# Requests of the first columns and weights moved from SyncE's to ScalarE's queue, and eight matmuls of ones behind the first k step

**Trace summary.** One profiled execution on the slowest core, in us unless ns is written; L12 is line 12 of the kernel. 1 busy time (PEld: TensorE's weight loads), 2 busy tenths in 40 slices (PEclk: granted clock), 3 DMA queues, 4 the chain that ended last, 5 costly groups with the idle time before them and its releaser, 6 DMA issues.

```text
span 468.6 us, 7861 instructions; the slowest of 8 cores (465.9 to 468.6 us)
## 1 busy us (share of the span) xinstructions
PE 456.5 (97%) x2933; PEld 343.0 (73%) x2933; DVE 288.8 (62%) x597; ACT 255.7 (55%) x651; POOL 144.5 (31%) x139
## 2 busy tenths in 40 slices
PE   6999999999999999999999999999999999999996
PEld 6675755789888889998898899888887775333432
DVE  2745676268959987885987788588768743100000
ACT  3836338844784595578468648846856652021111
POOL 1612039144631743373184246317200200000000
PEclk9899999999999999999999999999999999999999
DMA  7966998992311111121111111010509969999990
GB/s 191 350 215 220 336 308 308 326 339 96 115 46 41 50 46 45 47 91 46 41 50 46 45 46 45 2 29 17 180 2 284 320 218 305 327 345 343 341 322 23
DMA packets 10485, 76.72 MB, mean 164 GB/s; under 512 B 1168, under 2 KB 1616, under 8 KB 6992
## 3 DMA queue, kind: packets, MB, share of 16 engines
q1 hardware_dynamic: 10368, 76.18, 49.2%
q10 hardware_dynamic: 80, 0.03, 0.0%
HBM read 75.92 MB, written 0.29 MB: 163 GB/s over the span
## 4 chain that ended last, share of the span: by engine, by line
PE 88%; DMA 6%; DVE 3%; ACT 1%; issue 1%; SPq 1%; DVEq 0%; ACTq 0%
PE bank L708 27%; PE bank L966 9%; PE bank L1107 8%; PE bank L955 8%; DMA big<-in_wide_tiles 4%; PE bank L1128 4%; PE bank L767 3%; PE bank L993 3%; PE bank L880 3%; PE bank L887 2%; DMA xt<-in_x_tiles 2%; PE bank L859 2%; PE bank L752 2%; PE bank L723 2%; PE bank L779 2%; PE bank L979 2%
## 5 line engine op out<-in xcount | busy, mean ns | idle before, releaser
L1319 ACT CAST yr<-bank 128x512 fp32r<-128x512 f32 (+1 forms) x192 | 89.6, 520 | 78.3 <-PE bank L966 78.1
L708 PE MATMUL bank<-h_hi,wlo 128*128 128x512 f32 x192 | 86.8, 452 | 3.9 <-DVE h_lo L1428 3.0
L1656 DVE TENSOR_TENSOR pmat<-bank,cst 128x512 fp32r<-128x512 f32 (+1 forms) x112 | 72.0, 644 | 15.0 <-PE bank L966 12.4
L708 PE MATMUL bank<-h_hi,whi 128*128 128x512 f32 x192 | 76.1, 396 | 0.0
L708 PE MATMUL bank<-h_lo,whi 128*128 128x512 f32 x192 | 75.6, 394 | 0.0
L669 POOL CAST whi<-wraw 128x512 fp32r<-128x512 f32 x47 | 34.3, 730 | 126.6 <-PE bank L708 83.8
L955 PEld LDWEIGHTS bank<-pmat,yr 128*128 128x128 f32 x384 | 54.8, 189 | 22.0 <-DVE pmat L1656 9.5
L671 POOL TENSOR_TENSOR wlo<-wraw,whi 128x512 fp32r<-128x512 f32 x47 | 66.5, 1415 | 3.8
L966 PE MATMUL bank<-yr,pmat 128*128 128x256 f32 (+1 forms) x384 | 63.6, 288 | 0.0
L955 PE MATMUL bank<-pmat,yr 128*128 128x128 f32 x384 | 56.7, 270 | 0.4 <-DVE pmat L1656 0.2
L966 PEld LDWEIGHTS bank<-yr,pmat 128*128 128x128 f32 x384 | 51.4, 191 | 0.0
(11 more groups left out here) (227 smaller groups left out, 735.8 us busy)
## 6 DMA issues: line engine op xcount, KB each, us to landing
big<-in_wide_tiles SPq DMA_DIRECT2D x6, 2048.0 KB, 18.5
wraw<-in_kv_tiles SPq DMA_DIRECT2D x23, 512.0 KB, 3.6
late<-in_ffn_tiles SPq DMA_DIRECT2D x5, 2048.0 KB, 14.3
big<-in_out_tiles SPq DMA_DIRECT2D x4, 2048.0 KB, 16.4
big<-in_ffn_tiles SPq DMA_DIRECT2D x4, 2048.0 KB, 17.2
late<-in_down_tiles SPq DMA_DIRECT2D x3, 2048.0 KB, 20.4
dcmat<-decay_rows SPq DMA_DIRECT2D x8, 512.0 KB, 4.0
last<-in_ffn_tiles SPq DMA_DIRECT2D x2, 2048.0 KB, 17.8
```

The costliest lines, as they stand in the source:

```text
L708: mm = nc.tensor.matmul(bank[stream_bank(st)][:, :], w[m % RING][:, k % HALF, :], r[:, k, :], start=(k == 0 and j == 0), stop=(k == KD - 1 ...
L1319: op = nc.scalar.copy(yr[:, a, 2 * hf:2 * hf + 2, lo_half:hi_half, :], pair[:, :, lo_half:hi_half, :])
L1656: nc.vector.tensor_tensor(pmat[:, a, :, 0:cut], b4[a][:, :, 0:cut], over_tiles(LEVEL0 + i)[:, :, 0:cut], ALU.mult).then_inc(pm_done, 1)
```

**Timings so far.**

| what | value |
|---|---|
| time, median of 3 runs | 472.62 us (470.66 to 473.91) |
| profiled execution, its own time | 470.49 us |
| span of its slowest core (core 7) | 468.6 us |
| spans of its eight cores | 465.9 to 468.6 us |
| TensorE busy | 456.5 us (97%) |
| VectorE, ScalarE, GpSimd busy | 288.8, 255.7, 144.5 us |
| HBM traffic over the span | 163 GB/s |

**Task.**

```python
def rmsnorm(x, w):
    xf = x.astype(jnp.float32)
    y = xf * lax.rsqrt(jnp.mean(xf * xf, axis=-1, keepdims=True) + EPS)
    return (y * w.astype(jnp.float32)).astype(x.dtype)

def gdn_mixer(h, w_in, conv_w, a_log, dt_bias, norm_w, w_out):
    proj = h @ w_in            # q, k, v, z, b, a
    ...                        # causal convolution, silu, chunked delta rule
    return o.reshape(B, T, GDN_VAL_DIM).astype(h.dtype) @ w_out

x = x + gdn_mixer(rmsnorm(x, mix_norm_w[i]), ...)
x = x + swiglu(rmsnorm(x, ffn_norm_w[i]), ...)
return rmsnorm(x, final_norm_w)
```

**Change tried.** The columns and the two halves of the first weights are requested by ScalarE's queue, ahead of its table load, where SyncE's queue requested them between the pieces of x; SyncE's queue begins with x. TensorE runs eight more matmuls of the tile of ones between the first and the second k step of the first tile.

```diff
@@ -149,7 +149,7 @@
 PRIOR_COLS = 2 * P
 X_TILES = (1, 1, 2, 2, 2)
 EARLY = 2
-WARM = 20
+WARM, WARM_BETWEEN = 20, 8
 SUM_BANK = 0
 
 NLE_SET = "natural_log_exp_and_others"
@@ -525,8 +525,6 @@
 
         @block.sync
         def _(sp):
-            sp.dma_start(cols[:, :], columns).then_inc(vec_in, 16)
-
             def load_kv_tile(g, u):
 
                 n = TILES_GROUP * g + u
@@ -558,10 +556,6 @@
                 first = sum(X_TILES[:n])
                 sp.dma_start(xt[:, first:first + count, :].rearrange("p k t -> p (k t)"),
                              x_tiles[:, first * T:(first + count) * T]).then_inc(x_in[n], 16)
-                if n < 2:
-
-                    sp.dma_start(wraw[0][:, HALF * n:HALF * (n + 1), :].rearrange("p k n -> p (k n)"),
-                                 kv_tiles[0:P, HALF * n * P:HALF * (n + 1) * P]).then_inc((first_in, kv_in[0])[n], 16)
             sp.dma_start(ba_raw[:, :, :].rearrange("p k n -> p (k n)"), ba_cols).then_inc(ba_in, 16)
             load_kv_tile(0, 1)
             sp.dma_start(cst[:, 0:FIRST_TABLES, :].rearrange("p a b -> p (a b)"), consts[:, 0:FIRST_TABLES * P]).then_inc(ident_in, 16)
@@ -785,12 +779,16 @@
                     mm = nc.tensor.transpose(b4[5][:, t, :], kf[g % 2][:, t, :], ident)
                 mm.then_inc(kt_done, 1)
 
+            def keep_warm(n):
+                for _ in range(n):
+                    nc.tensor.matmul(bank[4][:, 0:P], ones[:, :], ones[:, :], start=True, stop=True)
+
             pe.wait_ge(ones_set, 1)
-            for _ in range(WARM):
-                nc.tensor.matmul(bank[4][:, 0:P], ones[:, :], ones[:, :], start=True, stop=True)
-
+            keep_warm(WARM)
             for k in range(KD):
                 project_kv(0, 0, k)
+                if k == 0:
+                    keep_warm(WARM_BETWEEN)
 
 
             pe.wait_ge(ba_ready, 1)
@@ -1149,6 +1147,10 @@
 
         @block.scalar
         def _(act):
+            act.dma_start(cols[:, :], columns).then_inc(vec_in, 16)
+            for n, landed in enumerate((first_in, kv_in[0])):
+                act.dma_start(wraw[0][:, HALF * n:HALF * (n + 1), :].rearrange("p k n -> p (k n)"),
+                              kv_tiles[0:P, HALF * n * P:HALF * (n + 1) * P]).then_inc(landed, 16)
             act.preload_act_table_set(NLE_SET)
             act.wait_ge(vec_in, 16)
             for k in range(KD):
```

**Effect.** Change in run time: +0.24%.

The change made the kernel slower by about a quarter of a per cent, where it was forecast to be faster by 1.8 us. Over 20 runs of each the median is 473.92 us (472.75 to 475.25) against 472.56 us (470.66 to 474.89); the ratio is 1.0024, 95% interval 1.0012 to 1.0035, or about 1.1 us more. (The profiled execution took 473.39 us.) In some executions of these kernels the cores of one die run at a lower granted clock and take some per cent longer; the ratios leave such executions out, and where medians and ratio differ a little, the ratio counts.

The account below looks back on a forecast made before the run. The prediction took x to bound the kernel where the change acts. Requests (0.6 us) and clock (1.63 us) gave core 7 about 2.2 us, core 0 at most the first; the slowest core about 1.8 us, so 470.8 us, range 468.4 to 473.4.

Parts of the forecast that it names:

- the first term: At the start, x's second and third pieces are requested about 0.9 and 1.3 us earlier, counted as a 0.6 us gain.
- The step on the clock: Behind the first k step, eight matmuls of ones fill TensorE's 2.32 us idle time, saving the 1.63 us half clock cost.
- way to slower: At the start, shared transfer engines delay x and ones precede ready products: about 2 us lost, 474.6 us; chance of slower 0.03.

**Why the prediction was wrong.**

The main cause: the first half of the first weights, which every product of the first four k steps needs, lands 2.1 to 3.7 us later on one core of each pair. It then starts TensorE's first product at 10.8 to 12.3 us instead of 8.4 to 9.2 us, and the slowest core sets the time. The kernel with only the requests moved, and no further ones, was 1.0017 times the kernel before (1.0002 to 1.0031), with the cast of the first weights (the first work on them) at 9.90 to 10.38 us on four cores and the gate projection of these at 20.42 us in the mean. With the full change the time was 1.0024 times (1.0012 to 1.0035) and that mean 20.41 us; before, the later core of each pair started it at 18.87 us in the mean.

**The step that failed: the first term, that three requests fewer in front of x bring x earlier, worth 0.6 us.** The prediction saw that the weights and x would compete, but priced it only as a smaller gain of x (0.6 us where the requests go out 0.9 and 1.3 us earlier). That the weights themselves could come later it put at nothing, without a reason. The requests did go out earlier. But x gained nothing where it counts: on the later core of each pair its second piece landed at 9.0 to 10.6 us after the change and at 9.5 to 10.0 us before, its third at 11.0 to 12.3 and at 11.4 to 11.9 us; only on the other four cores did the second piece land about 1.2 us earlier. And the weights had little to spare: on the slowest core before, ScalarE was idle for only 1.71 us between its work on them and the next piece of x. On one core of each pair they came 2.1 to 3.7 us later, and the moved requests, measured by themselves, cost about 0.8 us where they were to bring 0.6.

On one queue the weights stood behind one piece of x; on a queue of their own they stand beside all five. On one core, until the weights were there, 0.84 MB had moved before and 1.74 MB after, 1.22 MB of it from the other queue. With the third and later pieces of x held back until the weights had landed, the cast started by 7.71 us on every core, on the same second queue. (That kernel still took 1.0038 times the time of the kernel before, 1.0019 to 1.0056, as the held pieces of x then came late.) By the Trainium skill, page "DMA: Bandwidth & Descriptors", section "Queues, rings and completion order", each transfer engine takes turns, packet by packet, between the queues that have work for it. The trace agrees in that both queues had moved data by then, 0.52 MB from ScalarE's and 1.22 MB from SyncE's. By the section "Issuing engines are not separate DMA queues" of the same page, requests from several engines save only the time of issuing; here the weights were requested 0.45 us earlier, at 1.18 instead of 1.63 us, and lost their place in the order.

**The step on the clock was right where weights were early, and did not hold where they were late.** The prediction let the eight matmuls of ones close the gap behind the first k step, in 2.9 us, a length taken from the pace of the first forty records. With the ones alone, and all requests where they had been, the kernel was 0.9975 times the kernel before (0.9957 to 0.9992); the granted clock was 1.00 from 12 to 16 us on all cores, where four had 0.58 to 0.64, and the ones took 1.95 us, so their length was set too high. By itself this part brought 1.2 us, as much as the forecast of 1.8 us leaves for it beside the 0.6 us for x. With late weights the gap lies in front of the first k step: TensorE was idle for 4.31 us on the slowest core, the granted clock was 0.64 from 12 to 14 us and 0.50 from 14 to 16 us, and the ones took 3.16 to 3.56 us on three of the four late cores. (On the fourth, idle for 2.80 us, they took 1.95 us at full clock.) There they stand in front of products whose operands are ready: on the slowest core the second k step began at 16.36 us, and that step's `h_lo`, made from 12.59 us on in 0.75 us, had been ready for 3 us.

**The two parts do not add up.** Alone they measured about +0.8 us and -1.2 us, together +1.1 us. The ones save on cores that lose the clock behind the first k step, and on the late cores, which set the time, the move shifts the idle time ahead of it. There the mean start of the gate projection is 20.42 us without the ones and 20.41 us with them.

**The prediction's way to slower named the right frame and the wrong victim.** It said that two queues share the transfer engines, x comes later, and the ones stand in front of ready products on cores that never lost clock, for 474.6 us. The measured 473.92 us lies near that, but by another way, so the nearness is luck: it was the weights that came late, while x landed about when it had before, and the ones stood in front of ready products on the late cores too.

**Was it the weights' lateness, or a second queue as such?** With everything on one queue and the weights requested behind the third piece of x, the kernel with the ones was 1.0057 times the kernel before (1.0038 to 1.0076). Moving the columns alone changed nothing (1.0005, 0.9989 to 1.0022). Putting the weights' requests back and keeping the rest gave 0.9997 (0.9962 to 1.0031), which by its time alone does not show the cure. Its trace shows the start mended (gate projection at 17.30 to 18.60 us on all cores) and a wait of 1.0 to 3.5 us for a weight tile of the z projection, which ends at 74 to 76 us, on seven cores. It ran on another chip, where no trace of the kernel before was taken, so what makes these waits long is open.

**A limit that the prediction did not look for.** It expected that what the start gains mostly reaches the end. At about 75 us TensorE takes up a z tile that lands little before: on the slowest core before it already waited 0.30 us, and on another 0.57 us. With the ones alone three cores waited 1.3 to 1.7 us there and ended about 2 to 3.5 us behind the others. That this tile's landing is bound by the transfer rate of that stretch is argued from a DMA share of 0.82 to 1.01 on the eight cores between 70 and 78 us, in the run with the longest waits, and no run took that load away; it stays open.

**What to carry to other kernels.**

A request that stands early in one queue has an order that a second queue takes from it: move a small urgent load to another queue only if the bulk behind it is small, or is held back at a price that is known (here holding it back made the kernel 1.0038 times as long), and list for each operand of the first product what will be moving beside it. Look at the load that lands second, not only at the one that ends the wait: here it had 1.71 us to spare, and the move made it 2.1 to 3.7 us later on one core of each pair. Filler matmuls keep the clock only if they stand where the idle time is; when another part of the same change moves the idle time, they become work in front of ready products.

**What the runs showed of the hardware.**

In seven of the eight profiles of this case one core of each pair (0 and 1, 2 and 3, 4 and 5, 6 and 7) got an early load clearly later than the other, and which of the two it was changed from profile to profile: with the kernel before cores 1, 3, 5 and 7 (second piece of x used at 9.5 to 10.0 us against 8.3 to 8.7 us), with the change 1, 3, 4 and 7, with the requests moved alone 0, 2, 5 and 7, with the ones alone 0, 3, 4 and 6. The exception is the kernel whose weights were requested behind the third piece of x, where both cores of each pair had the weights late (cast at 9.64 to 11.50 us). Why one of a pair is behind was not tried.

The same sixteen records of ones took 1.95 us at full clock and 3.16 to 3.56 us where the clock was half for most of them. On the slowest core after, the granted clock was 0.64 from 12 to 14 us and 0.50 (1.2 GHz) from 14 to 16 us, after TensorE had been idle from 7.97 to 12.28 us.
